# Two-layer block with 16 routed experts: expert slots shared by two experts in halves of 64 rows

### Which function is being tuned?

```python
g_sel = argmax(t @ w_rg + b_rg)                       # one group of 4
top_v, top_i = top_k(softmax(e_logits of that group), 2)
comb = w_sel placed at expert e_id                    # (16, tokens)
def expert(acc, ew):
    wg, wu, wd, cw = ew                               # (1024,256) (1024,256) (256,1024) (tokens,)
    hid = silu(t @ wg) * (t @ wu)
    return acc + cw[:, None] * (hid @ wd)
```

### What does the change do?

Layer 0 has 18 slots in place of 20. Sixteen stay with one expert each; slots 13 and 15 are split in two halves of 64 rows, and each half holds up to 64 of an expert's tokens beyond 128. Layer 1 has 14 slots in place of 16. Twelve hold one expert each, and slots 9 and 11 are split among four experts that have at most 64 tokens. From its fourth slot on, layer 1's experts are chosen at run time. A split slot loads two sets of weights (a third buffer for down is added), and each of its matmuls becomes two, over 64 rows each, which write the two halves of the same bank. The tables of the split slots are computed inside the expert stage (`dve_over` after the first pair in layer 0; `dve_few` ahead of the first pair and `dve_few_rows` after it in layer 1) and not in the router ahead of it. The dense branch is taken when over 4 halves are needed in layer 0 or an expert has over 256 tokens, or when layer 1 has fewer than 4 such small experts or an expert with over 128.

```diff
-EXTRA = (4, 0)
+HALF = P // 2
+NX = 2
+NFULL, SPLIT_SLOTS, KNOWN = (16, 12), ((13, 15), (9, 11)), (16, 3)
+SLOTS = tuple(n + NX for n in NFULL)
...
+        w_dn.append(view(zone, 2, D))
...
+        def runs_of_slots(l):
+            x, y = SPLIT_SLOTS[l]
+            return [(0, x, 0), (x, y - 1, x + 1), (y - 1, NFULL[l], y + 1)]
+        def slot_sets(l):
+            sets, e, u = [], 0, NFULL[l]
+            for s in range(SLOTS[l]):
+                if s in SPLIT_SLOTS[l]:
+                    sets.append((u, u + 1))
+                    u += 2
+                else:
+                    sets.append((e,))
+                    e += 1
+            return sets
...
+        def dn_buffer(s, j):
+            return 2 if j else s % 2
...
-            for part_of, a, b in (("slots", 0, NE), ("extra_slots", NE, NSL)):
-                if a == b:
-                    continue
-                ps = claim(part_of, l)
-                PE.wait_ge(*at(part_of + "_of_tokens", l))
-                for n in range(2 * n_t):
-                    i = PE.matmul(ps[:, 0:2 * (b - a)].rearrange("p (s j) -> p s j", j=2), r["hot"][:, n, :], r["tok"][:, n, a:b, :], start=n == 0, stop=n == 2 * n_t - 1)
-                i.then_inc(*fill(part_of, l))
-                if part_of == "slots":
-                    pe_router_ada(l, 11)
+            pe_slot_tokens(l, "slots", 0, NE)
+            pe_router_ada(l, 11)
             pe_router_ada(l, 12)
...
-            dve_slot_table(l, 0, NE, "slots")
-            dve_extra(l)
+            if l == 0:
+                dve_slot_table(l, 0, NE, "slots", runs_of_slots(l))
+            else:
+                two = bank("slots", l)[:, 0:2 * NE].rearrange("p (s j) -> p s j", j=2)
+                v_step(DVE.tensor_copy(r["tab0"][:, 0:NE], two[:, :, 0]))
+                v_step(DVE.scalar_tensor_tensor(r["tabf"], two[:, :, 1], float(P), r["tab0"][:, 0:NE], ALU.mult, ALU.add))
+                DVE.tensor_copy(r["tabi"][:, 0:KNOWN[l]], r["tabf"][:, 0:KNOWN[l]]).then_inc(*drain("slots", l))
...
+        def dve_over(l):
+            r, n_2, NU = rv[l], 2 * len(mts[l]), 2 * NX
             iota_e = const[:, C_IO:C_IO + NE]
             eid, counts, most = r["eid"], r["counts"], r["most"]
+            over, over2, nth, cap, take, tke = r["over"], r["over2"], r["nth"], r["cap"], r["take"][:, 0:NU, :], r["tke"][:, 0:NU, :]
             DVE.wait_ge(*at("ranks", l, "drained"))
             v_step(DVE.tensor_copy(eid[:, 0:NE], iota_e))
             v_step(DVE.tensor_reduce(most[:, 0:1], counts, AX.X, ALU.max))
-            v_step(DVE.tensor_scalar(most[:, 0:1], most[:, 0:1], float(P * (2 if NX else 1)), None, ALU.is_gt))
-            if NX:
-                over, nth, take, cap, to2 = r["over"], r["nth"], r["take"], r["cap"], r["to2"]
-                v_step(DVE.tensor_scalar(over, counts, float(P), None, ALU.is_gt))
-                v_step(DVE.memset(nth[:, 0:1], 0.0))
-                for e in range(1, NE):
-                    v_step(DVE.tensor_tensor(nth[:, e:e + 1], nth[:, e - 1:e], over[:, e - 1:e], ALU.add))
-                v_step(DVE.tensor_tensor(most[:, 1:2], nth[:, NE - 1:NE], over[:, NE - 1:NE], ALU.add))
-                v_step(DVE.tensor_scalar(most[:, 1:2], most[:, 1:2], float(NX), None, ALU.is_gt))
-                v_step(DVE.tensor_tensor(most[:, 0:1], most[:, 0:1], most[:, 1:2], ALU.add))
-                v_step(DVE.tensor_tensor(take, nth.unsqueeze(1).to_broadcast([P, NX, NE]), const[:, C_IO:C_IO + NX].unsqueeze(2).to_broadcast([P, NX, NE]), ALU.is_equal))
-                v_step(DVE.tensor_tensor(take, take, over.unsqueeze(1).to_broadcast([P, NX, NE]), ALU.mult))
-                v_step(DVE.tensor_scalar(cap, nth, float(NX), None, ALU.is_lt))
-                v_step(DVE.tensor_tensor(cap, cap, over, ALU.mult))
-                v_step(DVE.tensor_scalar(cap, cap, float(P), float(P), ALU.mult, ALU.add))
-                v_step(DVE.tensor_tensor(to2, nth, iota_e, ALU.subtract))
-                v_step(DVE.tensor_scalar(to2, to2, float(P), float((NE - 1) * P), ALU.mult, ALU.add))
-                dve_row_sum(eid[:, NE:NSL], r["tke"], take, iota_e.unsqueeze(1).to_broadcast([P, NX, NE]))
+            v_step(DVE.tensor_scalar(most[:, 0:1], most[:, 0:1], float(2 * P), None, ALU.is_gt))
+            v_step(DVE.tensor_scalar(over, counts, float(P), None, ALU.is_gt))
+            v_step(DVE.tensor_scalar(over2, counts, float(P + HALF), None, ALU.is_gt))
+            v_step(DVE.tensor_tensor(cap, over, over2, ALU.add))
+            dve_sum_ahead(l, nth, cap)
...
+            dve_row_sum(eid[:, NE:NE + NU], tke, take, each(iota_e))
             DVE.tensor_copy(r["eid_i"], eid).then_inc(*up("experts_named", "eid", l))
             DVE.tensor_copy(r["most_i"], most[:, 0:1]).then_inc(*up("busiest_known", "most", l))
-            if NX:
-                member, wide_x = r["member"], r["of_extra"].rearrange("p n (x e) -> p n x e", e=NE)
-                dve_row_sum(member, wide_x, r["ch"].unsqueeze(2).to_broadcast([P, n_2, NX, NE]), take.unsqueeze(1).to_broadcast([P, n_2, NX, NE]))
-                v_step(DVE.tensor_tensor(member, member, r["hi"].unsqueeze(2).to_broadcast([P, n_2, NX]), ALU.mult))
-                dve_slot_tokens(l, member, NE, NSL, "extra_slots")
-                DVE.wait_ge(*at("extra_slots", l))
-                dve_slot_table(l, NE, NSL, "extra_slots")
-        def dve_places(l):
-            n_t, NX, r = len(mts[l]), EXTRA[l], rv[l]
-            n_2 = 2 * n_t
-            rk, ei, mv, fits, ch, tmp = r["rk"], r["ei"], r["mv"], r["fits"], r["ch"], r["tmp"]
+            rk, hi, q, mv, pos, second, fits, member = (r[n] for n in ("rk", "hi", "q", "mv", "pos", "second", "fits", "member"))
+            dve_row_sum(mv, r["tmp"], r["ch"], nth.unsqueeze(1).to_broadcast([P, n_2, NE]))
+            v_step(DVE.scalar_tensor_tensor(pos, mv, float(HALF), rk, ALU.mult, ALU.add))
...
+            v_step(dve_hot_rows(l))
+            dve_slot_tokens(l, member, NE, NE + NX, "extra_slots")
...
+        def dve_few(l):
+            r, NU, F = rv[l], 2 * NX, NFULL[l] - KNOWN[l]
+            iota_e = const[:, C_IO:C_IO + NE]
+            eid, nth, small, chosen, other, ahead, take, tke = (r[n] for n in ("eid", "nth", "small", "chosen", "other", "ahead", "take", "tke"))
+            DVE.wait_ge(*at("ranks", l, "drained"))
+            v_step(DVE.tensor_scalar(small, r["counts"], float(HALF), None, ALU.is_le))
+            v_step(DVE.scalar_tensor_tensor(small, iota_e, float(KNOWN[l]), small, ALU.is_ge, ALU.mult))
+            dve_sum_ahead(l, nth, small)
...
+            n = F + NU
+            dve_row_sum(eid[:, KNOWN[l]:KNOWN[l] + n], tke[:, 0:n, :], take[:, 0:n, :], iota_e.unsqueeze(1).to_broadcast([P, n, NE]))
+            DVE.tensor_copy(r["eid_i"][:, KNOWN[l]:KNOWN[l] + n], eid[:, KNOWN[l]:KNOWN[l] + n]).then_inc(*up("experts_named", "eid", l))
+            DVE.wait_ge(*at("eid", l))
+            dve_row_sum(r["tabs"][:, 0:F], tke[:, 0:F, :], take[:, 0:F, :], r["tabf"].unsqueeze(1).to_broadcast([P, F, NE]))
+            for x, y, t in runs_of_slots(l):
+                x = max(x, KNOWN[l])
+                t = t if x > KNOWN[l] else x
+                i = DVE.tensor_copy(r["tabi"][:, t:t + y - x], r["tabs"][:, x - KNOWN[l]:y - KNOWN[l]])
+                if y < NFULL[l]:
...
+            i.then_inc(*up("slots_shifted", "full_slots", l))
+        def dve_few_rows(l):
+            r, n_2, NU = rv[l], 2 * len(mts[l]), 2 * NX
...
+        def dve_extra_table(l):
+            DVE.wait_ge(*at("extra_slots", l))
+            dve_slot_table(l, NE, NE + NX, "extra_slots", [(NE + n, NE + n + 1, s) for n, s in enumerate(SPLIT_SLOTS[l])])
...
         def pe_gate_up(l, s):
             ps = claim("gate_up", l, s)
-            PE.wait_ge(*at("w_gu", l, s))
+            n = len(sets_of[l][s])
+            for j in range(n):
+                PE.wait_ge(*at("w_gu", l, s, j))
             for k in range(KC):
                 if k % 4 == 0:
                     PE.wait_ge(*at("gxT", l, s, k // 4, "drained"))
-                i = PE.matmul(ps[:], gxT[s % 2][:, k, :], w_gu[s % 3][:, k, :], start=k == 0, stop=k == KC - 1)
+                for j in range(n):
+                    rows = slice(j * HALF, (j + 1) * HALF) if n > 1 else slice(0, P)
+                    i = PE.matmul(ps[rows, :], gxT[s % 2][:, k, rows], w_gu[set_at[l][s, j] % 3][:, k, :], start=k == 0, stop=k == KC - 1)
             i.then_inc(*fill("gate_up", l, s))
...
         def pe_down(l, s):
-            PE.wait_ge(*at("w_dn", l, s))
+            n = len(sets_of[l][s])
+            for j in range(n):
+                PE.wait_ge(*at("w_dn", l, s, j))
             PE.wait_ge(*at("hidT", l, s, "drained"))
             for h in range(2):
                 ps = claim("down", l, s, h)
                 for k in range(2):
-                    i = PE.matmul(ps[:], hidT[s % 2][:, k, :], w_dn[s % 2][:, k, h * 512:(h + 1) * 512], start=k == 0, stop=k == 1)
```

(157 more changed lines are left out.)

96 lines of the change are left out of this document (53 added, 43 removed).

### What does the profiler show before the change?

The page is one execution under the profiler, slowest core; times in us unless marked ns, Lnnn a source line. Parts: engine busy times, 40 slices in busy tenths (PEclk is TensorE's granted clock), DMA queues, the critical chain, the costliest instruction groups (busy, mean ns, idle before and its releaser), DMA issues.

```text
span 1631.9 us, 15454 instructions
## 1 busy us (share of the span) xinstructions
PE 1524.0 (93%) x5482; PEld 802.4 (49%) x5482; DVE 839.5 (51%) x1752; ACT 391.0 (24%) x942; POOL 199.4 (12%) x257
## 2 busy tenths in 40 slices
PE   7999999999999999999599999989999888599996
PEld 3446455445555556644354444444554654345442
DVE  4332255313987886714645354376946553433236
ACT  2212354314002267512200000041025821100001
POOL 3221000002000004211011011220000412110001
PEclk9999999999999999999799999999999899699999
DMA  9658300212022214431889899840101042399994
GB/s 313 192 203 310 130 1 1 81 52 105 0 103 103 104 52 155 155 104 65 290 306 334 319 371 361 327 177 32 52 0 69 35 142 89 130 343 347 368 305 170
DMA packets 172489, 277.32 MB, mean 170 GB/s; under 512 B 13316, under 2 KB 101492, under 8 KB 172404
## 3 DMA queue, kind: packets, MB, share of 16 engines
q1 hardware_dynamic: 144468, 218.08, 38.7%
q0 software_dynamic: 8064, 29.36, 4.9%
q10 hardware_dynamic: 19872, 28.77, 4.8%
HBM read 251.97 MB, written 24.23 MB: 169 GB/s over the span
## 4 chain that ended last, share of the span: by engine, by line
PE 85%; DVE 7%; ACT 4%; issue 3%; DMA 1%; POOL 0%; ACTq 0%; DVEq 0%; POOLq 0%
PE psum L922 18%; PE psum L2183 15%; PE psum L395 13%; PE psum L2199 8%; PE psum L1736 7%; PE psum L666 4%; PE psum L289 2%; PE psum L2174 2%; PE psum L1357 2%; PE psum L1709 1%; PE psum L300 1%; ACT arena L1442 1%; PE psum L1389 1%; PE psum L650 1%; PE psum L1377 1%
## 5 line engine op out<-in xcount | busy, mean ns | idle before, releaser
L922 PE MATMUL psum<-arena 128*128 128x512 f32 (+1 forms) x864 | 298.0, 506 | 0.0
L395 PE MATMUL psum<-arena 128*128 128x512 f32 (+1 forms) x608 | 255.6, 576 | 4.8 <-issue 3.6
L2183 PE MATMUL psum<-arena 128*128 128x512 f32 x576 | 252.7, 597 | 3.0 <-DVE arena L318 3.0
L922 PEld LDWEIGHTS psum<-arena 128*128 128x128 f32 x864 | 163.5, 190 | 134.9 <-issue 126.1
L395 PEld LDWEIGHTS psum<-arena 128*128 128x128 f32 x608 | 114.2, 191 | 139.6 <-issue 136.7
L2183 PEld LDWEIGHTS psum<-arena 128*128 128x128 f32 x576 | 109.9, 192 | 140.5 <-issue 136.7
L2199 PE MATMUL psum<-arena 128*128 128x512 f32 x288 | 131.0, 598 | 4.1 <-issue 3.0
L2228 ACT ACTIVATE arena<-psum 128x256 f32<-128x256 f32 x36 | 13.8, 383 | 420.9 <-PE psum L2183 420.9
L1736 PE MATMUL psum<-arena 128*128 128x512 f32 x256 | 111.2, 593 | 2.9 <-DVE arena L1668 2.0
L1121 DVE SCALAR_TENSOR_TENSOR arena<-arena 128x512 f32<-128x512 f32 x120 | 90.2, 752 | 4.3
L2199 PEld LDWEIGHTS psum<-arena 128*128 128x128 f32 x288 | 51.8, 190 | 59.9 <-issue 59.9
(11 more groups left out here) (331 smaller groups left out, 1878.1 us busy)
## 6 DMA issues: line engine op xcount, KB each, us to landing
arena<-in_w_ada SPq DMA_DIRECT2D x24, 2048.0 KB, 8.2
arena<-in_w_gate SPq DMA_DIRECT2D x36, 1024.0 KB, 6.3
arena<-in_w_up SPq DMA_DIRECT2D x36, 1024.0 KB, 9.7
arena<-in_w_down SPq DMA_DIRECT2D x36, 1024.0 KB, 10.9
arena<-in_w_in SPq DMA_DIRECT2D x15, 2048.0 KB, 8.3
expert_out<-arena ACTq DMA_DIRECT2D x32, 512.0 KB, 7.7
arena<-in_w_out SPq DMA_DIRECT2D x6, 2048.0 KB, 7.7
arena<-feature_rows ACTq DMA_DIRECT2D x12, 512.0 KB, 5.3
```

Of the source, the lines that this page charges most:

```text
L395: i = PE.matmul(ps[:, 0:width], xT[:, k, t * P:(t + 1) * P], w[:, k, cols:cols + width], start=k == 0, stop=k == KC - 1)
L922: i = PE.matmul(ps[:, 0:n], w[:, k, f * P:(f + 1) * P], hT[:, k, ts[0] * P:ts[0] * P + n], start=k == 0, stop=k == KC - 1)
L2183: i = PE.matmul(ps[:], gxT[s % 2][:, k, :], w_gu[s % 3][:, k, :], start=k == 0, stop=k == KC - 1)
```

### What were the times without the change?

| What | Value |
|---|---|
| median of 3 runs | 1632.3 us |
| the profiled execution, its time and its span | 1633.33 us, 1631.9 us |
| mean granted TensorE clock of the span | 0.969 |
| TensorE (PE) busy | 1524.0 us, 93% |
| VectorE (DVE) busy | 839.5 us, 51% |
| PE matmul rows of gate and up, L2183 | x576, 252.7 us busy, 597 ns mean |
| PE matmul rows of down, L2199 | x288, 131.0 us busy, 598 ns mean |
| chain that ended last | PE 85%, DVE 7%, ACT 4% |
| moved by DMA | 277.32 MB, 170 GB/s mean |

### Did it help?

Faster: a run takes 1.5% less time than it did.

The changed kernel takes 1610.1 us (median of 4 runs, 1607.03 to 1610.67) against 1632.3 us before: a ratio of 0.985, 95% interval 0.9828 to 0.9871, or 22 us less. The interval lies clear of 1, so the kernel is faster, though by less than 2%. The prediction was 1600 us in a range of 1585 to 1616.

What follows compares the result with a forecast made beforehand. TensorE and the DMA engines were taken to limit the expert stages together. Slots -46, weights +14, router's table -3, VectorE stalls +2 and run-time choice +1 gave -32 us: 1600 us, between 1585 and 1616.

Steps and rivals of the forecast that it cites:

- DMA term: Pairs with a split slot: nine matrices, 11.5 MB, 8.6 us more than the matmuls; charged 7 us a layer, 14 in all.
- 46 us less for four slots of 11.6 us: Expert stages: two slots fewer in each layer, 46 us less if a split slot costs TensorE what a full one does.
- the ring loads ahead: Weight loads at split slots: loading ahead was a reason to charge a little less than one of a layer's two shortfalls.
- The start of layer 0: Router's table for extra slots leaves the path: 3 us less, about 4 of PE's 6.75 us wait staying for the gather.
- VectorE's new stalls: Table work, about 11 us of VectorE, falls between first and second pair beside gate and up: 2 us of new stalls.
- Choosing experts at run time in layer 1: Run-time choice of experts in layer 1's slots, counted as 1 us more.
- The way to the other side: Split slots: halves don't run at once, 24 records more each, 43 us in all, kernel 1643 us; slower had chance 0.08.
- A mean of 362 GB/s in a full window: Expert stages: DMA rate at share 1.00, used to price a pair's 8.4 MB at 23.2 us, 11.6 us a slot.

### Why was the prediction right in the main, with its DMA term too small?

Forecast were 1600 us, 32 us less than before; measured were 1610.1 us, 22 us less.

**Main cause: four slots fewer, because the two halves of a split slot run at once.** A split slot serves two experts with 64 rows each. The prediction counted 46 us less for four slots of 11.6 us, on the condition that the matmuls of 64 rows into different halves of a bank overlap. They do: a full and a split slot together took 14.05 us of gate and up, two full slots 13.90 us, and an ordinary pair takes 23.09 us in both kernels, so the four slots are worth 46.2 us. With matmuls that can't overlap (the first expert's over all 128 rows, the second's over the upper 64 again), the same kernel took 1633.65 us, level with the kernel before (ratio 1.0006, interval 0.9991 to 1.0021), and 16 records of 64 rows took 7.0 us, no less than 16 whole ones. The whole gain of 22 us rests on the overlap. The Trainium skill, page "TensorEngine Tiling (Array Packing)", section Overview, gives up to 2x where one dimension is 64 or less; here the trace agrees: 32 records of half width took the time of 16 whole ones.

**Nearly half of it was lost to the shortage of weights, more than charged.** The prediction said that the weights don't shrink, that a pair with a split slot is short of 8.6 us of transfer, and charged 7 us a layer, 14 in all. The runs show 10.0 and 10.1 us, 20 in all; this is the step that missed, a right mechanism with too small a size. The first split slot of a layer costs almost nothing (0.5 us), the second 9.5: 6.2 or 6.7 us of waiting for its weights, and 2.5 or 2.1 us by which the matmuls behind it were slower. The granted clock was 0.51 from 1004.0 to 1010.9 us in layer 0, its lower level of 1.2 GHz, and PE took up work again at 1005.7 us; at that clock for 5.2 us, about 2.6 us are lost (an estimate from these rows). The clock had no part in the sum.

That bytes make the wait is shown: with the second sets of layer 1 cut to one eighth, its wait was gone and layer 0's stayed at 6.4 us. Where the shortage comes from is shown too. It isn't a backlog from before: with small loads ahead of layer 1's split slots the wait was still 6.1 us. It begins with the first split slot, whose surplus costs no wait of its own. With the split slots moved apart, one ordinary pair between the two in layer 1 and two in layer 0, the wait was still 3.25 us in each, and it went to 0.19 us in layer 1 when gate and up of the slots in between were cut to one eighth as well. An ordinary pair has little to spare, because it keeps the DMA share at 0.99 to 1.01. That the ring of three weight buffers takes up one surplus and not two is argued from this; no run varies its depth. The prediction's "the ring loads ahead" was right for one split slot and not for the next.

**The start of layer 0.** Taking the table of extra slots off the path was put at 3 us, with about 4 of PE's 6.75 us of waiting left to the gather of the tokens; the gather now takes 5.1 us of waiting. The first gate and up began 1.4 us earlier in the profiled run. From the last short product of the router (807.80 us before, 808.22 us after) to the first gate and up it takes 12.3 us and not 14.2, so 1.8 us less; in the traces of five of the experiments, which have the same start, it takes 11.8 to 12.4 us, and 11.6 us in the sixth. So the term was about 1 us too large. These six began gate and up 2.1 to 5.6 us earlier than the kernel before, but part of that was gained ahead of the router's table.

**VectorE's new stalls.** The table work between the first two pairs (VectorE, 848.4 to 860.0 us) cost 1.65 us of waiting in layer 0, but the later stall at the third pair shrank from 2.96 to 1.44 us, so the stalls themselves come out even. Layer 0's first three pairs together still took 1.6 us more than before: the table's matmul is new between the second and third pair, and 0.9 us come from the first gate and up, which took 15.20 and not 14.31 us. The 2 us charged were near that sum, but in part by luck. Choosing experts at run time in layer 1 was put at 1 us; its first three pairs took 0.3 us more.

**Not foreseen: 2.9 us between the layers.** The code there is the same. 2.5 us of it lie between layer 0's last slots and the next projection: TensorE's granted clock there was 0.81 (1068.4 to 1095.4 us) against 0.86 in the same stretch before (1081 to 1106 us), and its 32 records of the first short product took 4.40 us and not 2.79. The six experiments lost 0.4 to 3.7 us between the layers, the one without overlap least. No run isolates why, and it stays open.

**The sum** of the traces is -46.2 for the slots, +20.1 for the pairs with split slots, -1.4 for the start, +1.9 for the first pairs and +2.9 between the layers, -22.7 us. Of the 9 us by which this falls short of the forecast of 32, 6 are the term for the weights and 3 the stretch between the layers; the start gave 1.6 less than forecast, and the first pairs cost 1.1 less, which nearly cancel.

**The way to the other side** was 1643 us without overlap. Its price of 43 us was right (10.8 us a split slot were measured), but longer split slots also give the loads time, and most of the wait and of the low clock goes, about 8 and 7 us in the two layers: 1633.65 us was measured. Two terms of one sum were tied, and I had added them as if they were free.

### What carries over to other kernels?

Two experts with few rows can share one pass of TensorE if their outputs go to different halves of a bank and their matmuls take turns; check in the trace that double the records take the same time. Sharing saves compute and no weights, so where transfers already fill the time of an ordinary step, the saving is capped by the surplus of bytes: count it over all shared steps together, since here the first cost 0.5 us and the second 9.5. Put such steps far apart: slots 9 and 15 in place of 13 and 15, and 7 and 11 in place of 9 and 11, gave 1600.5 us in place of 1610.1 at no cost in code.

### What did the runs show of the hardware?

The overlap doesn't need strict turns. With all 16 records of one half ahead of the 16 of the other, gate and up of a split slot took 19.25 - 7.0 = 12.2 us, less than the 13.9 us of the run without overlap, and with four and four records in turn (down) it took 3.67 us, as if taken one by one. So matmuls of one half can start while about four records of the other half, ahead of them in the order, are still to run; four is an estimate, (13.9 - 12.2) / 0.43 us a record. Windows over gate and up of that split slot show the same (us, PE busy and records in the window, PEclk, DMA share, GB/s):

```profile
973.50:974.00 0.50, 0.50 (x2) 1.00 1.04 426
975.50:976.00 0.50, 0.50 (x6) 1.00 1.10 356
977.50:978.00 0.50, 0.50 (x2) 1.00 1.11 348
```

Only around the change from one half to the other are more records under way than in a half by itself. No run varies how many records of one half stand in a row beyond 4 and 16.

The DMA view of the kernel after, 968 to 1006 us in 40 slices:

```profile
GB/s 343 417 406 419 423 397 423 431 397 418 418 423 418 369 352 349 351 345 348 347 350 348 367 386 371 396 406 414 378 360 388 419 359 358 348 348 349 389 401 414
```

And the same view of two parts of it, 968 to 981 us and 983 to 989 us:

```profile
DMA packets 1793, 5.30 MB, mean 408 GB/s; under 512 B 125, under 2 KB 628, under 8 KB 1792
...
DMA packets 2076, 2.09 MB, mean 349 GB/s; under 512 B 32, under 2 KB 2076, under 8 KB 2076
...
q1 hardware_dynamic: 2076, 2.09, 110.4%
```

Bytes move at different rates with the DMA share near 1. From 983 to 989 us SyncE's loads of gate and up are alone (the loads of down issued before had landed by 982.6 us, and no other queue moves bytes), in packets of 1.0 KB on average, at 349 GB/s. From 968 to 981 us, with down, gathers and stores and packets of 3 KB on average, it is 408 GB/s, and up to 431 GB/s in a slice. Whether the size of the packets or the mix of queues makes the difference isn't isolated. A mean of 362 GB/s in a full window is therefore no ceiling: 384 GB/s was reached over 24 us. The Trainium skill, page "DMA: Bandwidth & Descriptors", section Specifications, puts the HBM limit per core at about 358 GB/s; this kernel, with one core at work, measured above it.
